# Two transformer blocks on one core: the end of block 2 and its queries by token halves, from whole fp32 weights

## The chip, the cores and the metric

One core of a Trainium2 chip runs the whole program in one launch. The metric is device time in microseconds (us); lower is better. Before the change it is 1579.8 us, the median of three runs (1579.7 to 1580.3). Engines are named as the profile names them: PE (TensorE, the matrix engine), DVE (VectorE), ACT (ScalarE), POOL (GpSimd), SP (SyncE, which here only issues transfers). PSUM is the memory that PE writes, in eight banks.

## The reference, cut to what matters

The input has 256 tokens of width 1024. A first block is computed and then this second block, of which only the end is touched:

```python
merged = g[:, :, 0, :] * (y_a @ w_a_out) + g[:, :, 1, :] * (y_b @ w_b_out)
h = h + merged @ w_o
hn = rms_norm(h, norm2_g)
q = (hn @ wq).reshape(b, s, 8, 2, 128)                     # 8 heads, two halves of 128
sub = einsum('bshpd,hpnd->bshpn', q, subkeys)              # 128 keys for each half
s_top, i_top = top_k(sub, 16)
best, pos = top_k(s_top[..., 0, :, None] + s_top[..., 1, None, :], 16)
expert = the pair of keys that pos names                   # 16 of 16384 experts, per head
gate = softmax(best)
# for each token, over 8 heads * 16 experts = 128 rows of u_tab and v_tab:
a = gelu(hn . u_tab[expert]);   h = h + sum(gate * a * v_tab[expert])
```

All is fp32. The 256 tokens are two halves of 128. For each half and each of 128 (head, rank) places, one row of 2048 floats (u and v side by side, 8 KB) is fetched for each of 128 tokens: 256 gathers of 1.05 MB, 268.4 MB in all.

## The kernel before, in words

Every engine has a program of its own, in a fixed order written out by small planners; semaphores join them. Activations stand with features on partitions and tokens along the columns.

**Weights.** SP loads 512 KB tiles (128 x 1024 floats) into `ring`, eight slots. A split makes two fp32r parts of each: ACT casts the high part (L1025), DVE subtracts for the low one (L1411), into `WR`. PE then does three matmuls of 256 columns for each block of 128 x 128 weights (L585 to L587 in `three`), 24 for a tile of eight blocks.

**The end of block 2.** `SEC` ends with tiles `g`, `wa` (4 tiles, y_a @ w_a_out) and `wb` (4 tiles, y_b @ w_b_out). DVE joins them with the gates (L1987; L1996 and L1999), ACT, POOL and DVE split the merged rows, `wo` takes 8 tiles, DVE adds each into the residual `XT` (L2134), ACT and DVE make and split the next block's input. Then `PEER`, the list that `peer_order` returns, is followed by all engines: the queries `wq` 0 and 1 (head 0), their products with the subkeys (`sub`, L965), the norm, four transposes of h (`turn_h`, L992), and the routing of head 0 (`route`, DVE from L2148 to L2226), which gives the first gather indices at L2180. The queries of heads 1 to 7 follow on PE before any of the gathered rows is used.

**The gather phase.** POOL issues the gathers (L2343), DVE takes each row's dot product with hN (L2248), ACT does gelu, the gate and a diagonal matrix (L1386, L1390, L1396), PE multiplies the v part by that diagonal into PSUM (L1005, two matmuls of 512 columns for a gather). Work goes by pairs of gathers, pair c = 0 to 127, the first 64 for the first token half. Beside the pairs, each head's routing is done in steps 0 to 4, one for a pair. There are 17 gather buffers of 8 KB for each partition: 7 early ones, then `ring`, `WF` (the place of `WR`) and `HF` as the weights leave them. A gather into a buffer waits until PE has used the row that stood there.

Of the kernel before, what the change touches and what calls it, by code (L numbers as in the profile page):

```python
# [234 lines left out]
def peer_order(early, late):  # L235

    out = [("query", 0), ("sub", 0), ("query", 1), ("sub", 1), ("norm",)] + [("turn_h", t, h) for t in range(2) for h in range(2)]
    out += [("route", 0, 0, 2), ("route", 0, 0, 3)]
    for hd in range(1, 8):
        out.append(("queries", hd))  # L240
        if hd == 1:
            out.append(("route", 0, 0, 4))
        if hd >= 3:
            out.append(("route", 0, 1, hd - 3))
    work = [("route", t, hd, p) for t in range(2) for hd in range(8) for p in range(5)][10:]
    routed, buf, use = {(0, 0), (0, 1)}, {}, {}

    def more():
        if work:
            out.append(work.pop(0))  # L250
            if out[-1][3] == 3:
                routed.add(out[-1][1:3])

    free = list(range(early + late))
# [9 lines left out]
    for c in range(128):  # L264
        t, k0 = divmod(2 * c, 128)
        while (t, k0 // 16) not in routed:
            more()
        out.append(("gather", t, k0))
        out.append(("dot", t, k0))
        if c == 40:  # L270
            out.extend([("turn_y", i // 2, i % 2) for i in range(4)])
        if c % 8 < 5:
            more()
        out.append(("second", t, k0))
        if c == 67:
            out.append(("finish", 0))
    out.append(("finish", 1))
# [2274 lines left out]
```

## Time and profile before

| | |
|---|---|
| median of 3 runs | 1579.8 us |
| profiled execution: its span, first to last instruction | 1577.3 us |
| outside the span, against the median | 2.5 us |
| PE busy | 1418.1 us (90%) |
| DVE busy | 1121.3 us (71%) |
| ACT busy | 618.1 us (39%) |
| POOL busy | 403.3 us (26%) |
| gathers (queue 0 with 29 MB of other loads) | 298.08 MB |
| loads issued by SP | 136.62 MB |

The span is the time that the table's busy shares refer to; a busy PE is not PE at its peak. The share of the DMA engines is given by stretch; over a whole kernel made of unlike stages its mean says little.

### The profile page before, as it was taken

To read this page: it belongs to the slowest core of one execution; us is meant where nothing else is said; L and a number is where in the kernel's file an instruction comes from. 1 tells how busy PE (TensorE), PEld (TensorE's weight loads), DVE (VectorE), ACT (ScalarE), POOL (GpSimd) and SP (SyncE) were. 2 spreads that over 40 slices of the span, in tenths; PEclk is the share of its full clock that TensorE was granted. 3 is DMA by queue.
4 is the path that set the end of the run, shared out by engine and by line. 5 is a ranking of instruction groups with operands and counts; after the bars stand their busy time and mean duration, and the time that the engine had idled before them with its cause. 6 is when DMAs were issued, how large, how long until landed. Compare 5 with 4: busy or idle time off the path is not lost.

```text
span 1577.3 us, 19688 instructions
## 1 busy us (share of the span) xinstructions
PE 1418.1 (90%) x7237; PEld 1050.6 (67%) x7237; DVE 1121.3 (71%) x2287; ACT 618.1 (39%) x1353; POOL 403.3 (26%) x385
## 2 busy tenths in 40 slices
PE   8899999999999999999999998888887777777777
PEld 6688888889888999999889994333333333333322
DVE  3876775557876687777898778677777666666754
ACT  4222122213566444445565654333333333333322
POOL 0000010001200100011006236544454444444440
PEclk9999999999999999999999999999999998999999
DMA  8754585445642366555545589999999999999996
GB/s 323 272 191 143 167 287 191 159 138 171 209 147 67 121 201 187 170 176 170 160 134 163 197 330 401 420 421 422 422 421 422 420 422 421 421 422 421 422 422 282
DMA packets 86191, 435.95 MB, mean 276 GB/s; under 512 B 9488, under 2 KB 13584, under 8 KB 53072
## 3 DMA queue, kind: packets, MB, share of 16 engines
q0 software_dynamic: 45024, 298.08, 46.9%
q1 hardware_dynamic: 41072, 136.62, 26.8%
q8 instruction: 58, 0.95, 0.2%
q14 instruction: 37, 0.30, 0.1%
HBM read 433.61 MB, written 1.05 MB: 276 GB/s over the span
## 4 chain that ended last, share of the span: by engine, by line
PE 63%; DMA 15%; DVE 15%; ACT 4%; issue 1%; POOL 1%; SPq 0%; ACTq 0%; DVEq 0%; POOLq 0%
PE ps L585 15%; PE ps L586 15%; PE ps L587 15%; PE ps L1005 13%; DMA HF<-in_puv,AB 8%; DMA WF<-in_puv,AB 4%; DMA work<-in_puv,AB 2%; DVE WR L1411 2%; DVE work L2248 1%; PE ps L623 1%; DVE HF L2248 1%; PE ps L764 1%; ACT L1386 1%; DVE ring L2248 1%; ACT WR L1025 1%
## 5 line engine op out<-in xcount | busy, mean ns | idle before, releaser
L585 PE MATMUL ps<-HR,WR 128*128 128x256 f32 (+2 forms) x1224 | 389.1, 318 | 8.5 <-DVE WR L1411 6.9
L586 PE MATMUL ps<-HR,WR 128*128 128x256 f32 (+2 forms) x1224 | 384.4, 314 | 0.0
L587 PE MATMUL ps<-HR,WR 128*128 128x256 f32 (+2 forms) x1224 | 384.4, 314 | 0.0
L1411 DVE TENSOR_TENSOR WR<-ring,WR 128x1024 fp32r<-128x1024 f32 (+1 forms) x245 | 285.6, 1172 | 118.7 <-ACT WR L1025 117.2
L1025 ACT CAST WR<-ring 128x1024 fp32r<-128x1024 f32 (+1 forms) x245 | 241.8, 993 | 291.7 <-PE ps L587 291.6
L585 PEld LDWEIGHTS ps<-HR,WR 128*128 128x128 f32 x1224 | 233.7, 191 | 26.1 <-issue 7.3
L586 PEld LDWEIGHTS ps<-HR,WR 128*128 128x128 f32 x1224 | 233.8, 191 | 14.0 <-issue 0.2
L587 PEld LDWEIGHTS ps<-HR,WR 128*128 128x128 f32 x1224 | 233.6, 191 | 14.0
L585 PE MATMUL ps<-AR,WR 128*128 128x256 f32 (+1 forms) x535 | 165.4, 309 | 0.9 <-DVE AF L1818 0.9
L586 PE MATMUL ps<-AR,WR 128*128 128x256 f32 (+1 forms) x535 | 164.9, 308 | 0.0
L587 PE MATMUL ps<-AR,WR 128*128 128x256 f32 (+1 forms) x535 | 164.9, 308 | 0.0
L1005 PE MATMUL ps<-HF,AB 128*128 128x512 f32 x252 | 121.0, 607 | 35.2 <-ACT AB L1396 35.2
L1005 PE MATMUL ps<-work,AB 128*128 128x512 f32 x128 | 84.5, 797 | 74.7 <-ACT AB L1396 74.7
L1005 PE MATMUL ps<-ring,AB 128*128 128x512 f32 x256 | 119.0, 616 | 6.0 <-ACT AB L1396 6.0
L1005 PE MATMUL ps<-WF,AB 128*128 128x512 f32 x256 | 113.5, 594 | 3.8 <-ACT AB L1396 3.8
L2248 DVE CUSTOM_DVE_ANT_0 WF<-WF,AF 128x1024 f32<-128x1024 f32 x64 | 77.4, 1224 | 55.6 <-DMA WF<-in_puv,AB 55.6
L2276 POOL DMA_DIRECT2D AB<-in_w_adaT x56 | 29.8, 532 | 336.3 <-DVE Mr L1422 236.5
L1386 ACT ACTIVATE AB<-AB 128x2 f32<-128x2 f32 x129 | 25.8, 200 | 228.7 <-DVE AB L2248 228.5
L2248 DVE CUSTOM_DVE_ANT_0 HF<-HF,AF 128x1024 f32<-128x1024 f32 x63 | 76.6, 1221 | 49.6 <-DMA HF<-in_puv,AB 49.6
L1005 PEld LDWEIGHTS ps<-HF,AB 128*128 128x128 f32 x252 | 46.2, 191 | 96.2 <-ACT AB L1396 48.0
L1005 PEld LDWEIGHTS ps<-work,AB 128*128 128x128 f32 x128 | 29.6, 245 | 118.6 <-ACT AB L1396 87.1
L585 PEld LDWEIGHTS ps<-AR,WR 128*128 128x128 f32 x535 | 102.9, 192 | 5.9 <-DVE AF L1818 1.0
(335 smaller groups left out, 2245.3 us busy)
## 6 DMA issues: line engine op xcount, KB each, us to landing
AB<-in_w_adaT POOLq DMA_DIRECT2D x56, 512.0 KB, 4.6
ring<-in_f1i SPq DMA_DIRECT2D x44, 512.0 KB, 4.6
ring<-in_f2i SPq DMA_DIRECT2D x44, 512.0 KB, 3.6
ring<-in_w SPq DMA_DIRECT2D x29, 512.0 KB, 3.5
ring<-in_f1o SPq DMA_DIRECT2D x21, 512.0 KB, 3.9
ring<-in_f2o SPq DMA_DIRECT2D x16, 512.0 KB, 3.6
ring<-in_wq SPq DMA_DIRECT2D x16, 512.0 KB, 4.4
ring<-in_w_ada SPq DMA_DIRECT2D x12, 512.0 KB, 9.1
```

The costliest lines, as they stand in the source:

```text
L585: e.matmul(o, l[0], r[0], start=first, stop=False)
L586: e.matmul(o, l[0], r[1], start=False, stop=False)
L587: return e.matmul(o, l[1], r[0], start=False, stop=last)
L623: x = e.matmul(o[0:2, 128 * which:128 * which + 128], scv[:, k, :], w[:, k, :], start=k == 0, stop=k == 7)
L764: x = e.matmul(o, PT[:, s[1] % 4, k, :], kvN[:, k, 128 + 64 * (hd % 2):192 + 64 * (hd % 2)], start=k == 0, stop=k == 3)
L1005: x = e.matmul(psum[ab + h][:, :], D[:, nd % 8, :], gbuf[n][:, 1024 + 512 * h:1536 + 512 * h], start=k == 0, stop=k == 127)
L1025: e.copy(WS[:, m % NSP, 0, 0:nk * cols], ring[:, ring_of(m) % NS, 0:nk * cols]).then_inc(s_hi, 1)
L1386: e.activation(w_, w_, ACT.Gelu_apprx_tanh).then_inc(*ac.to("gelu", t_, ks[0]))
L1411: e.tensor_tensor(WS[:, m % NSP, 1, 0:nk * cols], ring[:, ring_of(m) % NS, 0:nk * cols], WS[:, m % NSP, 0, 0:nk * cols].bitcast(F32), ALU. ...
L2248: e.tensor_tensor_reduce(u_, u_, hN[:, t_, :], 1.0, 0.0, ALU.mult, ALU.add, av[:, t_, k:k + 1]).then_inc(*dv.to("dot", t_, k))
L2276: e.dma_start(AB[:, 3072 + 1024 * s_:4096 + 1024 * s_], T["w_adaT"][i]).then_inc(s_a[s_], 16)
```

## The change

`peer_order` is rewritten and takes over the end of block 2. The tiles of `wb`, `wo` and `wq` (28) are no longer split: they are loaded whole as fp32 into `ring`, `WF` and `HF` (24 places, the last four `wq` tiles reuse four) and multiplied in fp32, one matmul for each 128 x 128 block. `wb`, `wo` and queries 0 and 1 are done for the first 128 tokens; then the first head is routed and the gathers begin. The second half of `wb`, and queries 2 and 3, stand ahead of the first use of a row; the second half of `wo`, the other queries and the second half's norm and transposes stand among the gather pairs (`beside`), and so do the routings (`choice`). Gather buffers: four early ones, one free after `wb`, and 13 that come free as whole tiles are used up; 18 in all. The residual is added into the PSUM sum by matmuls with the identity (`turn_y`), where it was transposed and added at the end.

```diff
-    work += [("proj", "wa", j) for j in range(4)] + [("proj", "wb", j) for j in range(4)]
+    work += [("proj", "wa", j) for j in range(4)]
...
+RAW = [("wb", c) for c in range(4)] + [("wo", d) for d in range(8)] + [("wq", j) for j in range(16)]
...
+def beside():
+
+    at = {1: [("query", 4, 0, 128)], 2: [("query", 5, 0, 128)], 3: [("wo", 1, 0)]}
+    at.update({2 + d: [("wo", 1, d)] for d in range(2, 8)})
+    at.update({10: [("query", 6, 0, 128)], 11: [("query", 7, 0, 128)], 12: [("norm", 1), ("turn_h", 1, 0), ("turn_h", 1, 1)]})
+    at.update({13 + j: [("query", j, 128, 256)] for j in range(4)})
+    at.update({18 + 2 * j: [("query", 4 + j, 128, 256)] for j in range(4)})
+    at.update({17 + 2 * j: [("query", 8 + j, 0, 256)] for j in range(8)})
+    return at
...
+def choice():
+
+    at = {}
+    for hd, c in ((1, 0), (2, 5), (3, 12), (4, 20), (5, 26), (6, 32), (7, 38)):
+        at.update({c + p: ("route", 0, hd, p) for p in range(5)})
...
+    for c in range(4):
+        out += [("wb", 0, c), ("wb out", 0, c)]
+    for d in (0, 2, 3, 4, 5, 6, 7):
+        out += [("wo", 0, d)] + [("wo out", 0, x) for x in ((0, 1) if d == 0 else (d,))]
+    out += [("first",), ("query out", 0, 0, 128), ("query out", 1, 0, 128), ("sub", 0), ("sub", 1), ("norm", 0),
+            ("turn_h", 0, 0), ("turn_h", 0, 1), ("route", 0, 0, 2), ("route", 0, 0, 3), ("route", 0, 0, 4)]
+    for c in range(4):
+        out += [("wb", 1, c), ("wb out", 1, c)]
+    for j in (2, 3):
+        out += [("query", j, 0, 128), ("query out", j, 0, 128)]
+    extra, routes = beside(), choice()
+    done = {("wb", 1, c): -1 for c in range(4)}
+    for c in range(128):
+        t, k0 = divmod(2 * c, 128)
+        out += [("gather", t, k0), ("dot", t, k0)]
+        out += extra.get(c, [])
+        if c in routes:
+            out.append(routes[c])
...
+        out.append(("second", t, k0))
...
+        gbuf = [work[:, 0:2048], work[:, 2048:4096], AA[:, 2048:4096], AA[:, 6144:8192]]
+        NE = len(gbuf)
+        later = [((("wb", 1, 3),), AA[:, 8840:10888])]
...
+            def whole(key, i, rhs, ks, ready):
+                o = (bank(*key) if ks[0] == 0 else bank_of(*key))[:, 0:rhs[0].shape[1]]
+                q.wait_ge(*raw_in(i))
+                w = raw_at(i).rearrange("p (k c) -> p k c", k=8)
+                for k in ks:
+                    q.wait_ge(*ready(k))
+                    x = e.matmul(o, w[:, k, :], rhs[k], start=k == 0, stop=k == 7)
...
+            for i, (w, n) in enumerate(RAW):
+                s_ = raw_slot(i)
+                if i < 8:
+                    q.wait_ge(s_lo, NW - NS + i + 1)
+                elif i < 16:
+                    q.wait_ge(*mm.at("w", NW - 4 + (i - 8) // 2))
+                elif i < 24:
+                    q.wait_ge(*mm.at("w", NW - 1))
+                else:
+                    q.wait_ge(*mm.at(RAW[s_][0], 1, RAW[s_][1]))
+                e.dma_start(raw_at(i), T[w][n]).then_inc(s_raw[s_], 16)
+                if i == 15:
+                    q.wait_ge(*dv.at("ps", "wa", 3))
+                    e.dma_start(skw, T["sk"]).then_inc(s_k, 16)
```

Where the order moves, on PE before: between the second query's split matmuls and the third's stand the product with the subkeys, the norm and all transposes of h; no row is multiplied before the last query.

```order
5247 L585 MATMUL ps<-HR,WR 128x256
5248 L586 MATMUL ps<-HR,WR 128x256
5249 L587 MATMUL ps<-HR,WR 128x256
5250 L965 MATMUL ps<-XT,AB 128x128
5251 L972 MATMUL ps<-kc,work 128x1
5252 L973 MATMUL ps<-kc,work 128x1
5255 L992 MATMUL ps<-kc,AF 128x128 x16
5256 L585 MATMUL ps<-HR,WR 128x256
```

On PE after, from the last split tile (`wa`, three rows) on: L999 is `wb` (four tiles of 8 matmuls), L980 with `ring` or `WF` is `wo` and then queries 0 and 1, L1017 the products with the subkeys, L1039 the transposes of one half, L1058 the gathered rows.

```order
4912 L628 MATMUL ps<-HR,WR 128x256
4913 L999 MATMUL ps<-AB,ring 128x128 x32
4914 L980 MATMUL ps<-AF,ring 128x128 x32
4915 L980 MATMUL ps<-AF,WF 128x128 x48
4916 L1017 MATMUL ps<-XT,AB 128x128 x2
4917 L1022 MATMUL ps<-kc,AB 128x1 x8
4918 L1039 MATMUL ps<-kc,AF 128x128 x8
4919 L999 MATMUL ps<-AB,ring 128x128 x32
4920 L980 MATMUL ps<-AF,WF 128x128 x16
4922 L1058 MATMUL ps<-work,AB 128x512 x4
4923 L980 MATMUL ps<-AF,HF 128x128 x8
4924 L1058 MATMUL ps<-AF,AB 128x512 x4
```

112 matmuls of 128 columns now stand between the last `wa` tile and the first product with the subkeys; 48 more and then a pair's rows with a tile between pairs follow.

On POOL the gathers, before (the first 17 issues; the names are the buffers' places): seven go out behind one wait, the next ones wait only for weights that leave `ring` and `WF`.

```order
45 L2343 DMA AF<-in_puv,AB 128x2048 [waits pe_group,dve_result]
46 L2343 DMA AF<-in_puv,AB 128x2048
47 L2343 DMA HF<-in_puv,AB 128x2048 x2
48 L2343 DMA work<-in_puv,AB 128x2048 x2
49 L2343 DMA AF<-in_puv,AB 128x2048
50 L2343 DMA ring<-in_puv,AB 128x2048 [waits low_part]
51 L2343 DMA ring<-in_puv,AB 128x2048 [waits low_part,dve_result]
53 L2343 DMA WF<-in_puv,AB 128x2048 [waits pe_group] x4
```

And after: four go out, the fifth waits for DVE (`wb`'s second half), the sixth for PE, and from the seventh on each waits for a row used three pairs earlier.

```order
43 L2344 DMA work<-in_puv,AB 128x2048 [waits pe_group,dve_result]
44 L2344 DMA work<-in_puv,AB 128x2048
45 L2344 DMA AF<-in_puv,AB 128x2048 x2
46 L2344 DMA AF<-in_puv,AB 128x2048 [waits dve_result]
47 L2344 DMA ring<-in_puv,AB 128x2048 [waits pe_group]
48 L2344 DMA work<-in_puv,AB 128x2048 [waits pe_group] x2
49 L2344 DMA AF<-in_puv,AB 128x2048 [waits pe_group] x3
```

The planner's buffer list gives six buffers up to pair 10, a seventh at pair 11, then one more at pairs 13, 19, 21, 24, 26, 30, 31, 32, 37, two at 39 and the last at 40.

## Rows read from the trace of the kernel before

**Rows 1.** The page's slices: 40 equal ones of the span, GB/s moved by DMA.

```profile
GB/s 323 272 191 143 167 287 191 159 138 171 209 147 67 121 201 187 170 176 170 160 134 163 197 330 401 420 421 422 422 421 422 420 422 421 421 422 421 422 422 282
```

**Rows 2.** Windows: length, busy of PE, PEld, DVE, ACT, POOL; PEclk, DMA share, GB/s.

```profile
917.00:945.00 28.00, 28.00 (x236) 28.00 (x235) 20.07 (x46) 14.46 (x23) 9.99 (x9) 1.00 1.00 402
945.00:950.00 5.00, 5.00 (x44) 5.00 (x44) 4.30 (x12) 0.79 (x4) 3.32 (x3) 1.00 0.74 279
960.00:1561.00 601.00, 478.36 (x1063) 204.88 (x1061) 413.61 (x996) 203.20 (x688) 279.02 (x239) 0.93 1.01 421
1561.00:1569.60 8.60, 6.28 (x14) 2.68 (x15) 3.70 (x6) 3.46 (x13) 0.00 (x0) 1.00 0.24 99
```

**Rows 3.** DMA queue of SP's loads between 917 and 960 us.

```profile
q1 hardware_dynamic: 432, 1.57, 9.0%
```

**Rows 4.** DVE timeline, dots near the end; start, duration, [idle before <- releaser].

```profile
1504.10 1.22 DVE L2248 CUSTOM_DVE_ANT_0 work<-work,AF 128x1024 f32<-128x1024 f32 x1 [1.26 <-DMA work<-in_puv,AB]
...
1541.36 1.23 DVE L2248 CUSTOM_DVE_ANT_0 HF<-HF,AF 128x1024 f32<-128x1024 f32 x1 [1.25 <-DMA HF<-in_puv,AB]
...
1569.61 1.23 DVE L2248 CUSTOM_DVE_ANT_0 HF<-HF,AF 128x1024 f32<-128x1024 f32 x1 [1.23 <-DMA HF<-in_puv,AB]
```

**Rows 5.** POOL timeline: the first gather's issue.

```profile
915.12 1.05 POOL L2343 DMA_INDIRECT AF<-in_puv,AB  x1 [14.22 <-DVE AB L2180]
```

**Rows 6.** PE timeline: first matmul of wb, then of wo; the second subkey product.

```profile
866.48 0.28 PE L585 MATMUL ps<-HR,WR 128*128 128x256 f32 x1
...
878.00 0.28 PE L585 MATMUL ps<-AR,WR 128*128 128x256 f32 x1
...
908.42 0.49 PE L965 MATMUL ps<-XT,AB 128*128 128x128 f32 x2 [0.46 <-ACT AB L1032]
```

**Rows 7.** PE timeline: four fp32 matmuls of 128 columns, new weights each, and the next.

```profile
833.25 1.13 PE L934 MATMUL ps<-AB,AF 128*128 128x128 f32 x8 [1.43 <-POOL AF L2309]
834.13 0.36 PE L585 MATMUL ps<-HR,WR 128*128 128x256 f32 x1
```

**Rows 8.** DVE timeline: wo's residual add; head 0's top 16 and routing.

```profile
895.48 0.42 DVE L2134 SCALAR_TENSOR_TENSOR XT<-ps,XT 128x256 f32<-128x256 f32 x1 [0.99 <-PE ps L587]
...
905.42 0.29 DVE L2148 MAX8 AF<-AF 128x8 f32<-128x128 f32 x1
...
907.02 1.21 DVE L1411 TENSOR_TENSOR WR<-ring,WR 128x1024 fp32r<-128x1024 f32 x1
...
910.83 0.14 DVE L1460 TENSOR_SCALAR small<-ps 128x2 f32<-128x2 f32 x1
...
914.67 0.17 DVE L2180 CAST AB<-AF 128x8 uint32<-128x8 f32 x1
```

**Rows 9.** PE timeline: eight records are two gathers' four matmuls; after an idle time.

```profile
1065.55 3.60 PE L1005 MATMUL ps<-AF,AB 128*128 128x512 f32 x8
...
1079.26 3.78 PE L1005 MATMUL ps<-work,AB 128*128 128x512 f32 x4 [4.96 <-ACT AB L1396]
```

**Rows 10.** DMA issues between 945 and 946.5 us: KB, us from issue to landing.

```profile
ring<-in_puv,AB POOLq DMA_INDIRECT x1, 6.0
```

**Rows 11.** All engines, timeline: a pair without a routing step, from dot to PE.

```profile
1545.01 0.08 DVE L2248 DVE_READ_ACCUMULATOR2_ANT AB<- 128x1 f32 x1
...
1546.20 1.98 PE L1005 MATMUL ps<-HF,AB 128*128 128x512 f32 x4 [1.28 <-ACT AB L1396]
```

**Rows 12.** The chain that ended last, in time: a pair with an exp.

```profile
965.03 0.01 DVE AB L2248
...
968.31 1.28 ACT L1386
...
970.67 1.55 PE ps L1005 x3
```

**Rows 13.** ACT timeline: the norm's table load and the transposes' four copies.

```profile
909.23 1.28 ACT L1037 ACT_TABLE_LOAD   x1
...
911.50 2.42 ACT L1376 ACTIVATE AF<-ps,small 128x512 f32<-128x512 f32 x4
```

More of the change, by code:

```diff
@@ L232, in alone @@
     return [(k0,), (k0 + 1,)] if (t, k0) == (1, 126) else [(k0, k0 + 1)]
[L235 to L254, printed above, removed]
+RAW = [("wb", c) for c in range(4)] + [("wo", d) for d in range(8)] + [("wq", j) for j in range(16)]
@@ L262, in peer_order @@
         use[n] = times + 1, (t, k)
[L264 to L277, printed above, removed]
     return out, buf
@@ new lines, in last_use, with both, place @@
+        def last_use(i):
+            w, n = RAW[i]
+            return ("query", n) if w == "wq" else (w, 1, n)
+        def both(at):
+            return tuple(last_use(max(i for i in range(28) if place(i) == (at[0], at[1] + n))) for n in range(2))
+        def place(i):
+            s = raw_slot(i)
+            return ("HF", s - 16) if s > 15 else ("ring", ring_slot(s)) if s < 8 else ("WF", pair_at(s))
+        gbuf = [work[:, 0:2048], work[:, 2048:4096], AA[:, 2048:4096], AA[:, 6144:8192]]
@@ new lines, in program @@
+        NE = len(gbuf)
+        later = [((("wb", 1, 3),), AA[:, 8840:10888])]
+        for i in range(4):
+            later.append((both(("ring", 2 * i)), ring[:, 2 * i:2 * i + 2, :].rearrange("p s c -> p (s c)")))
+            later.append((both(("WF", 2 * i)), WF[:, 2048 * i:2048 * i + 2048]))
+            later.append((both(("HF", 2 * i)), HF[:, 2048 * i:2048 * i + 2048]))
+        later.append((tuple(("query", j) for j in range(16)), AA[:, 4096:6144]))
+        gbuf += [x[1] for x in later]
@@ L530, in program @@
+        NB = len(gbuf)
+        s_g = [sem(f"row_in{i}") for i in range(NB)]
+        PEER, GB = peer_order(NE, [x[0] for x in later])
         NA = 16
@@ L2228, in vector_program @@
             for s in PEER:
[L2229 to L2233 removed]
+                if s[0] == "wb out":
+                    gate_wb(*s[1:])
+                elif s[0] == "wo out":
+                    _, t_, d = s
+                    x_ = XT[:, d, 128 * t_:128 * t_ + 128]
+                    q.wait_ge(*mm.at("wo", t_, d))
+                    q.wait_ge(*po.at("x1", d))
+                    e.scalar_tensor_tensor(out=x_, in0=bank_of("wo", t_, d)[:, 0:128], scalar=0.5, in1=x_, op0=ALU.mult,
+                                           op1=ALU.add).then_inc(*dv.to("ps", "wo", t_, d))
+                    dv.also("x2", t_, d)
                 elif s[0] == "sub":
```

370 lines of the change are left out of this document (161 added, 209 removed).

## Prediction

> **What bounds the kernel now.** I read the slices first: DMA moves 120 to 330 GB/s while the dense stages run, and from the 25th slice to the last but one 401 to 422 [rows 1]. The windows say it sharply: from 960 to 1561 us the DMA engines are busy all the time at 421 GB/s, while PE is busy 478 us of 601, DVE 414, ACT 203 and POOL 279 [rows 2]. So the last 650 us are a stream of bytes, and the end comes when the last row has landed. The dots near the end each wait for their row and come 2.48 us apart (15 steps from 1504.10 to 1541.36), the last at 1569.61 [rows 4]; 7.7 us of dot, gelu, matmul, copy and store follow to the span's end. The stream begins when head 0 has been routed: POOL issues the first gather at 915.12, released by the index cast on DVE [rows 5], and bytes flow from about 917.
>
> An account of 917.0 to 1569.6 in time that 421 GB/s would need: lost are 28 x (1 - 402/421) = 1.3 us at the start, 5 x (1 - 279/421) = 1.7 at 945 to 950, 0.2 up to 960, and 8.6 x (1 - 99/421) = 6.6 at the end, where a few DMA engines finish after the others [rows 2]. So 3.2 us are starvation, 6.6 the drain, and 642.8 are bytes, 270.6 MB: 268.4 of gathers, 1.57 of late `wq` tiles [rows 3], the rest the first half's output and small change. Ahead of 917 the bound is PE: it has no gap from `wb` (866.48) to `wo` (878.00) and to query 0, and the time of a split tile is 11.52/4 = 2.88 us [rows 6].
>
> **The start of the stream.** Between `wa` and the first subkey product stand 14 tiles before and 14 now. Before, the second product starts at 908.42 [rows 6]. Now each tile is 8 fp32 matmuls of 128 columns. The nearest row: four such with new weights each start at 833.25, the next instruction at 834.13, so 0.22 us each, 1.76 a tile [rows 7]; 14 tiles take 24.6 us. From 866.48 PE is through at 891.1. The merged rows are ready in time (two DVE operations on 256 elements at 0.42 for each `wb` tile [rows 8], against 1.76 on PE); the last h block is covered by ten matmuls of the two queries (2.2 us against two operations of about 0.4). The tail then serializes: before, the first top-16 was made beside query 1; now both products come within 0.7 us. DVE starts at about 892.0 and takes 1.6 for each (905.42 to 907.02), so 895.2, then from the norm to the cast 4.2 (910.83 to its end at about 915.0) [rows 8]: 899.5. The first gather is issued at 899.55, **15.6 us earlier**, bytes from 901.4.
>
> The weights don't hold this up: the first eight whole tiles go by the same low-part gates as before, the next eight as `wa`'s tiles end up to 866.5, and subkeys and eight more, 5.2 MB, take 13 us and are in by about 881.
>
> **The bytes.** Four `wq` tiles (2.1 MB) reuse `wo`'s places and load among the gathers; before it was 1.57 MB. The stream is 271.1 MB, 644.0 us at 421: **+1.2**. The drain of 6.6 stays. With no starvation at all the last row would land at 901.4 + 644.0 + 6.6 = 1552.0, 17.6 us earlier than 1569.6; that is 15.6 + 3.2 - 1.2. What the few buffers starve is to be put back.
>
> **Starvation, x.** Six buffers are three pairs. One turn of a buffer: PE done, 0.1 to POOL, 6.0 from issue to landing on a nearly empty queue [rows 10], 2.5 for its partner, 1.2 dot, 1.2 from the dot to PE [rows 11], 1.72 for its matmuls (3.44 a pair: eight records are 3.60 with the pipeline's end [rows 9]): 12.7 us. DMA needs 6 x 2.485 = 14.9 for six, so the turn alone doesn't starve. PE does nearly: a pair is 3.44 + 1.76 = 5.2 us against DMA's 4.97.
> The first turn: DVE, after the index, does the rest of the first routing (about 4 us, as much again as from the norm to the cast, then 2 waiting for exp with its table load) and `wb`'s second half (eight operations of 0.42, overlapping, 2.9), and starts the dots at about 908.8, though the row is there at 905.5. PE has idled and its first row ends near 915.8 (914.2 at the higher clock, up to 917 at the lower: after 4.96 us of idle, four records took 3.78 us, not 1.88 [rows 9]). Gather 6 can then move bytes at 918.1; gathers 0 to 5 are through at 916.3. Start gap 1.8.
> From there gather pair p, in a place used k = p - buffers/2 earlier, is late by 1.8 + PE's work in pairs 1 to k, less DMA's time for the pairs and 5.0 for the four tiles; with the buffer list this is 11.7 + work(k) - 4.97 p. Checkpoints:
> p = 10, k = 7: 7 x 3.44 + 8 tiles x 1.76 + 0.45 = 38.6, so 0.6 us.
> p = 18, k = 14 (8 buffers): 14 x 3.44 + 14 x 1.76 + two subkey products 0.9 + the second half's norm and transposes 1.7 (my estimate) = 75.4. Pair 12 also has a chain of two table loads (1.28 each) and two copies of 0.6 [rows 13] on ACT before its gelu, about 6.2 us where PE has 1.7 of work: +4.5. So 79.9, and 2.1 us.
> p = 28, k = 22 (12 buffers), with three queries of 256 columns (3.44 each): 127.0, so -0.5.
> It hovers at nothing for 25 pairs, so stalls of PE count in full. A pair with exp has 5.6 us from last dot to PE (965.03 to 970.67) and not 1.2 [rows 12]. DVE's residual add behind it ties DVE to PE in pairs 3 to 9; there I put 1.0 (pair 3, two tiles cover it), 2.8 (pair 8) and 0.7 (top-16 in pair 6): 4.5. In all 2.1 + 4.5 = 6.6, **x = 7**. From pair 30 on there are 13 to 18 buffers and PE needs 3.44 of 4.97: nothing more.
> Bounds of x: 1 (higher clock at the first row, all stalls hidden) and 16 (every turn of three pairs in the first eleven is 18.5 us, the 12.7 with an exp's 4.4 and more beside, so 3.6 too long, 13 in all, and a start gap of 3).
>
> **The sum.** The last row lands at 1552.0 + 7 = 1559.0, 10.6 earlier. The tail is the same work (two copies from PSUM where two additions were). Span 1577.3 - 10.6 = 1566.7; the profile is 2.5 below the median, so 1579.8 - 10.6 = 1569.2, and I say **1569**.
>
> **Rivals.**
> (a) The stream is starved far more, x of 10 to 16, 1572 to 1578: three pairs of buffers can't hide the routing. One mechanism of it: a table switch holds ACT for twice its record of 1.28 us; the four on the path of pairs 3, 8 and 12 then cost 5.1 more, x is 12 and the time 1574; of the chance of (a) I give it 0.03, since the exp pair's chain goes on after one record's length [rows 12]. This is what the Trainium skill's page ScalarE: Activation LUTs, What ACT_TABLE_LOAD costs, counts: 2.66 us for each switch, load and drain. By that figure it would be 4 x 1.38 = 5.5 us and 1574.7. For (a) otherwise: little slack in the count, and DVE has 2.4 us of dots, about 2 of routing and 0.4 of adds in each 4.97. Against: turn 12.7 against 14.9.
> (b) It is hardly starved, x under 4, 1563 to 1566: the four late tiles fill the holes, and DVE and ACT run ahead of PE.
> (c) Slower: an fp32 matmul of 128 columns with new weights costs its two weight loads. A load's record is 0.19 us, so 0.38 for each of the 112 matmuls, 18 us in all; the first gather would be 2.4 us later than before, the tiles among the pairs would be 3.0 us, and the time 1587 or more. Against it: 0.22 [rows 7], though only over four in a row. It decides from (10.6/112) + 0.22 = 0.31 us on.
> (d) The change doesn't act: the first gather is bound by something other than PE. The gapless PE chain speaks against; then 1580.
>
> **Chances.** Forecast (x from 4 to 10, 1566 to 1572): 0.52. (b) 0.17, (a) 0.20, (c) 0.06, (d) 0.05. The range 1563 to 1577 holds (b), the forecast and nearly all of (a), 0.86. A change under 0.2% (3.2 us) can't be told from none: faster 0.84 (all but the end of (a), (c) and (d)), same 0.07, slower 0.09.
>
> **What would show it.** The whole tiles 1.76 us apart on PE; first gather near 899.5; the last dot near 1559; GB/s of 421 from about pair 30, and between 905 and 1050 windows below 421 that add to 7 us, the first near 916, others at pairs 8 to 18; `wq`'s last four loads among the first gathers. Wrong it is if the tiles are slower, if POOL waits long for rows in the first eleven pairs, or if the dip in GB/s goes on past pair 30.

## The result, and the profile after

The changed kernel takes 1577.98 us in the median of 20 runs, the kernel before 1579.78 in 20; the ratio is 0.9987, 95% interval 0.9981 to 0.9993. That is 1.8 us less where 10.6 were forecast, and 0.1% is less than the 0.2% that the prediction named as the least that can be told from none; the interval leaves out 1 all the same, so a small gain is there. The profiled execution of the changed kernel has a span of 1578.0 us; it took 1580.1 us, 2.1 above the median.

Two stretches make the account: from `wb`'s first matmul to the first gather's issue, and from there to the last dot.

Timelines of PE, POOL and DVE, after (start, duration, idle time before and its releaser):

```profile
869.04 7.31 PE L999 MATMUL ps<-AB,ring 128*128 128x128 f32 x64
876.19 7.31 PE L980 MATMUL ps<-AF,ring 128*128 128x128 f32 x64
...
894.67 0.46 PE L1017 MATMUL ps<-XT,AB 128*128 128x128 f32 x2 [0.22 <-ACT AB L1085]
...
902.22 1.05 POOL L2344 DMA_INDIRECT work<-in_puv,AB  x1 [37.60 <-DVE AB L2185]
...
1570.32 1.22 DVE L2258 CUSTOM_DVE_ANT_0 ring<-ring,AF 128x1024 f32<-128x1024 f32 x1 [1.23 <-DMA ring<-in_puv,AB]
```

The first stretch was 915.12 - 866.48 = 48.6 us [rows 5, 6]; it is now 902.22 - 869.04 = 33.2. That is 15.5 us less. The second was 1569.61 - 915.12 = 654.5 [rows 4, 5]; it is now 668.1, 13.6 more. The difference of the two, 1.9 us, is close to the 1.8 of the medians. `wb` itself starts 2.6 us later in this execution than in that of before [rows 6], which is why this execution is no faster than before's; the kernels below that share all work up to there issue their first gather anywhere between 898.9 and 902.8, so this is the spread of one execution.

The page's slices, after (GB/s moved by DMA), answer to [rows 1]: the 24th to 26th slice are at 371, 381 and 353.

```profile
GB/s 313 263 209 130 169 279 210 153 139 166 218 147 68 118 191 185 171 171 183 156 137 183 226 371 381 353 421 421 422 421 422 421 422 422 421 422 421 421 422 283
```

Windows, after (length; busy of PE, PEld, DVE, ACT, POOL; PEclk, DMA share, GB/s), answer to [rows 2]:

```profile
902.00:925.00 23.00, 18.26 (x102) 13.19 (x102) 17.24 (x52) 5.68 (x19) 10.64 (x10) 0.93 0.91 358
925.00:930.00 5.00, 5.00 (x25) 3.09 (x24) 4.83 (x16) 2.61 (x6) 2.44 (x3) 1.00 0.95 313
930.00:940.00 10.00, 7.50 (x45) 5.40 (x44) 5.74 (x16) 5.09 (x17) 2.23 (x3) 1.00 0.99 374
940.00:950.00 10.00, 10.00 (x47) 6.23 (x46) 4.09 (x9) 2.83 (x10) 3.63 (x4) 1.00 0.93 355
950.00:960.00 10.00, 8.86 (x44) 5.82 (x43) 8.98 (x32) 3.13 (x12) 5.18 (x4) 1.00 1.02 424
960.00:970.00 10.00, 5.39 (x24) 3.46 (x23) 8.50 (x23) 5.84 (x17) 4.03 (x3) 0.91 0.99 399
970.00:980.00 10.00, 10.00 (x41) 5.86 (x41) 4.34 (x8) 2.56 (x10) 3.95 (x4) 0.92 0.85 309
980.00:990.00 10.00, 10.00 (x47) 6.18 (x45) 3.06 (x6) 2.98 (x8) 5.00 (x5) 1.00 0.96 392
990.00:1000.00 10.00, 7.01 (x30) 4.37 (x30) 6.22 (x23) 5.54 (x15) 1.65 (x2) 0.83 0.81 339
1000.00:1010.00 10.00, 10.00 (x49) 6.42 (x48) 9.66 (x28) 3.16 (x9) 5.09 (x5) 1.00 0.66 234
1010.00:1562.00 552.00, 463.38 (x1188) 218.78 (x1186) 366.69 (x888) 185.02 (x629) 242.61 (x220) 0.94 1.01 421
1562.00:1570.30 8.30, 6.27 (x14) 2.69 (x15) 3.70 (x6) 3.22 (x12) 0.00 (x0) 1.00 0.23 97
```

From 1010 us on the stream is full. Ahead of that each window loses its length times (1 - GB/s / 421). From 904.1, when bytes flow, to 925 that is 1.4 us; from 925 to 950, where pair 3 with head 1's exp stands, 4.0; from 950 to 970 0.4; from 970 to 990, after pair 8 with head 2's exp, 3.4; from 990 to 1010, around pair 12 with the second half's norm, 6.4. In all 15.6 us, where the prediction put 7.

A second execution of the same kernel says which of these shares are steady. Its windows:

```profile
904.00:925.00 21.00, 16.45 (x87) 11.41 (x86) 16.15 (x48) 6.65 (x22) 9.80 (x9) 0.92 0.95 368
925.00:950.00 25.00, 22.95 (x115) 15.11 (x114) 15.69 (x43) 10.15 (x33) 8.41 (x8) 1.00 0.99 396
950.00:970.00 20.00, 14.80 (x62) 8.82 (x62) 15.65 (x48) 9.06 (x28) 8.36 (x7) 0.94 1.01 419
970.00:990.00 20.00, 20.00 (x97) 13.02 (x96) 7.51 (x15) 4.87 (x15) 10.29 (x9) 0.97 0.90 345
990.00:1010.00 20.00, 17.02 (x69) 9.98 (x68) 16.88 (x51) 10.10 (x26) 6.94 (x6) 0.91 0.74 286
```

They lose 2.6, 1.5, 0.1, 3.6 and 6.4 us, 14.2 in all. What is lost after pair 8 and around the norm is nearly the same in both; how the loss ahead of 970 us falls on the start and on pair 3 is not.

What stands behind the largest of them, the norm's, in the timelines of ACT, DVE, PE and POOL of the first execution:

```profile
986.38 1.28 ACT L1090 ACT_TABLE_LOAD   x1
...
991.22 0.16 DVE L1494 TENSOR_SCALAR small<-ps 128x1 f32<-128x1 f32 x1 [5.89 <-PE ps L1022]
...
991.49 1.21 DVE L2258 CUSTOM_DVE_ANT_0 work<-work,AF 128x1024 f32<-128x1024 f32 x1
...
991.61 0.20 ACT L1090 ACTIVATE small<-small 128x1 f32<-128x1 f32 x1 [3.94 <-DVE small L1502]
991.90 1.26 ACT L1412 ACTIVATE AF<-ps,small 128x512 f32<-128x512 f32 x2
993.18 1.28 ACT L1420 ACT_TABLE_LOAD   x1
...
995.54 3.64 PE L1058 MATMUL ps<-ring,AB 128*128 128x512 f32 x4 [2.98 <-ACT AB L1430]
...
1001.68 1.16 POOL L2344 DMA_INDIRECT work<-in_puv,AB  x1 [9.73 <-DVE AB L2258]
```

DVE stands for 5.9 us in front of the norm's sums, though the next row has landed: its dot at 991.49 follows without idle time. Only then come ACT's root, its two copies, the table load and the gelu, and PE is idle for 3 us; POOL's next gather waits 9.7: the matmuls that free its buffer are the next row's on PE, from 999.02 on.

One turn of a buffer, on POOL, DVE, DVE (the partner's dot), PE and POOL again, after:

```profile
937.89 0.94 POOL L2344 DMA_INDIRECT work<-in_puv,AB  x1 [6.99 <-PE ps L1058]
...
946.58 1.21 DVE L2258 CUSTOM_DVE_ANT_0 work<-work,AF 128x1024 f32<-128x1024 f32 x1
...
949.91 1.22 DVE L2258 CUSTOM_DVE_ANT_0 work<-work,AF 128x1024 f32<-128x1024 f32 x1 [2.11 <-DMA work<-in_puv,AB]
...
952.24 3.70 PE L1058 MATMUL ps<-work,AB 128*128 128x512 f32 x8 [0.23 <-ACT AB L1430]
...
954.50 1.93 POOL L2344 DMA_INDIRECT work<-in_puv,AB  x1 [2.55 <-PE ps L1058]
```

That is 16.6 us, one of the shorter turns here (they go up to 21.2 ahead of the seventh buffer); the prediction worked out 12.7, with 6.0 from issue to landing [rows 10] where 8.7 pass here to the dot, and 2.5 for the partner where it is 3.3.

### The profile page after: what moved, and what is told of

Read it like the earlier page. It is cut to its first block, busy times and chain, and to the rows that moved or that the text cites. A ratio compares the mean times of both kernels' runs of the same rounds, so it can differ in the third digit from the quotient of the medians.

```text
span 1578.0 us, 19887 instructions
## 1 busy us (share of the span) xinstructions
PE 1437.4 (91%) x7373; PEld 1069.4 (68%) x7373; DVE 1082.8 (69%) x2267; ACT 592.5 (38%) x1339; POOL 380.1 (24%) x376
## 4 chain that ended last, share of the span: by engine, by line
PE 65%; DVE 17%; DMA 12%; ACT 4%; issue 1%; POOL 0%; SPq 0%; ACTq 0%; DVEq 0%; POOLq 0%
PE ps L1058 16%; PE ps L626 14%; PE ps L627 13%; PE ps L628 13%; DMA WF<-in_puv,AB 9%; PE ps L980 4%; DVE WR L1445 2%; DMA AF<-in_puv,AB 1%; ACT L1420 1%; DVE AF L2258 1%; DVE ring L2258 1%; PE ps L664 1%; DVE WF L2258 1%; DVE HF L2258 1%; DMA ring<-in_w_adaT 1%
## 5 line engine op out<-in xcount | busy, mean ns | idle before, releaser
L626 PE MATMUL ps<-HR,WR 128*128 128x512 f32 (+2 forms) x1064 | 344.1, 323 | 8.8 <-DVE WR L1445 7.8
L627 PE MATMUL ps<-HR,WR 128*128 128x512 f32 (+2 forms) x1064 | 339.8, 319 | 0.0
L628 PE MATMUL ps<-HR,WR 128*128 128x512 f32 (+2 forms) x1064 | 339.6, 319 | 0.0
L1445 DVE TENSOR_TENSOR WR<-ring,WR 128x1024 fp32r<-128x1024 f32 (+1 forms) x217 | 251.1, 1164 | 112.4 <-ACT WR L1078 112.3
L626 PEld LDWEIGHTS ps<-HR,WR 128*128 128x128 f32 x1064 | 203.3, 191 | 26.2 <-issue 8.2
L627 PEld LDWEIGHTS ps<-HR,WR 128*128 128x128 f32 x1064 | 203.4, 191 | 14.1 <-issue 0.2
L628 PEld LDWEIGHTS ps<-HR,WR 128*128 128x128 f32 x1064 | 203.3, 191 | 13.9
L1058 PE MATMUL ps<-AF,AB 128*128 128x512 f32 x264 | 132.1, 631 | 34.0 <-ACT AB L1430 34.0
L626 PE MATMUL ps<-AR,WR 128*128 128x256 f32 (+1 forms) x471 | 147.7, 314 | 2.4 <-DVE AF L1852 2.4
L628 PE MATMUL ps<-AR,WR 128*128 128x256 f32 (+1 forms) x471 | 147.1, 312 | 0.0
L627 PE MATMUL ps<-AR,WR 128*128 128x256 f32 (+1 forms) x471 | 147.1, 312 | 0.0
L1058 PE MATMUL ps<-ring,AB 128*128 128x512 f32 x200 | 105.6, 655 | 24.2 <-ACT AB L1430 24.2
L1058 PEld LDWEIGHTS ps<-AF,AB 128*128 128x128 f32 x264 | 50.1, 200 | 96.4 <-issue 48.0
L1058 PE MATMUL ps<-work,AB 128*128 128x512 f32 x152 | 80.0, 657 | 31.8 <-ACT AB L1430 31.8
L1058 PE MATMUL ps<-WF,AB 128*128 128x512 f32 x224 | 103.8, 598 | 4.5 <-ACT AB L1430 4.5
L2344 POOL DMA_INDIRECT AF<-in_puv,AB x66 | 77.3, 1171 | 117.4 <-PE ps L1058 111.1
L1058 PE MATMUL ps<-HF,AB 128*128 128x512 f32 x184 | 90.8, 623 | 12.0 <-ACT AB L1430 12.0
L2258 DVE CUSTOM_DVE_ANT_0 AF<-AF 128x1024 f32<-128x1024 f32 x66 | 80.2, 1221 | 25.8 <-DMA AF<-in_puv,AB 25.6
L1456 DVE CUSTOM_DVE_ANT_0 AB<-AB 128x1024 f32<-128x1024 f32 x80 | 94.4, 1220 | 4.5 <-DMA AB<-in_w_adaT 4.5
```

The costliest lines, as they stand in the source:

```text
L626: e.matmul(o, l[0], r[0], start=first, stop=False)
L627: e.matmul(o, l[0], r[1], start=False, stop=False)
L628: return e.matmul(o, l[1], r[0], start=False, stop=last)
L1058: x = e.matmul(psum[ab + h][:, :], D[:, nd % 8, :], gbuf[n][:, 1024 + 512 * h:1536 + 512 * h], start=k == 0, stop=k == 127)
L1445: e.tensor_tensor(WS[:, m % NSP, 1, 0:nk * cols], ring[:, ring_of(m) % NS, 0:nk * cols], WS[:, m % NSP, 0, 0:nk * cols].bitcast(F32), ALU. ...
L1456: e.tensor_tensor_reduce(o, src, sbc[:, s, :], 1.0, 0.0, ALU.mult, ALU.add, Mr[:, i, s:s + 1]).then_inc(*dv.to("ada row", i, s))
```

## The experiments

The theory behind them at first was coupling: DVE and ACT take PE's tiles in their fixed order, and where PE is late with one, the dots of rows that have landed stand behind it. The rivals: six buffers alone, PE's load, the late `wq` loads, the table loads. The ratio is of medians over 2 to 20 executions of each kernel. "Stretch" is from the first gather's issue to the last dot in one profiled execution, and the last column says how far that execution's whole time lay from its kernel's median; the run of the changed kernel once more (below) says how far a stretch can be trusted.

| kernel | ratio to before, 95% | first gather | stretch | execution less median |
|---|---|---|---|---|
| before | | 915.12 | 654.5 | |
| changed | 0.9987 [0.9981, 0.9993] | 902.22 | 668.1 | +2.1 |
| changed, again | 0.9984 [0.9974, 0.9993] | 902.06 | 667.2 | +0.9 |
| norm in pair 24 | 0.9989 [0.9980, 0.9999] | 898.93 | 665.9 | -4.6 |
| adds a pair later | 0.9983 [0.9973, 0.9992] | 901.08 | 667.7 | +0.3 |
| no exponential | 0.9956 [0.9939, 0.9972] | 901.17 | 664.3 | +1.1 |
| before, six buffers | 1.0779 [1.0760, 1.0797] | 916.09 | 778.8 | +1.1 |
| before, changed's buffers | 1.0210 [1.0195, 1.0225] | 916.59 | 687.3 | +0.6 |
| light tiles | 0.9969 [0.9957, 0.9982] | 899.20 | 662.8 | -2.7 |
| before, eight buffers | 1.0216 [1.0197, 1.0234] | 916.55 | 685.8 | -1.6 |
| rows one at a time | 0.9988 [0.9978, 0.9997] | 902.76 | 667.9 | +2.1 |
| last wq loads late | 1.0001 [0.9992, 1.0010] | 901.76 | 671.5 | +3.2 |
| query 4 ahead | 0.9985 [0.9977, 0.9994] | 899.88 | 667.9 | 0.0 |
| gates from tanh | 0.9979 [0.9970, 0.9987] | 901.07 | 663.9 | -1.7 |
| all moved | 0.9967 [0.9955, 0.9979] | 902.06 | 665.1 | +0.7 |
| norm taken apart | 0.9957 [0.9944, 0.9971] | 900.41 | 662.3 | -0.7 |
| all moved, norm apart | 0.9935 [0.9921, 0.9948] | 901.13 | 659.9 | 0.0 |
| the same, adds later | 0.9923 [0.9910, 0.9937] | 902.63 | 658.9 | +2.3 |

**The changed kernel once more.**

> The changed kernel once more, for the spread of one execution's stretch from first gather to last dot (668.1 before) and of the first gather's time (898.9 to 902.8 over the six kernels that have the same work up to there).

The stretch is 667.2 beside 668.1, so a part of 1 us in one execution says nothing, and one of 2 little.

**The norm in pair 24.**

```diff
-    at.update({10: [...], 11: [...], 12: [("norm", 1), ("turn_h", 1, 0), ("turn_h", 1, 1)]})
+    at.update({10: [...], 11: [...]})
+    at[24] = at[24] + [("norm", 1), ("turn_h", 1, 0), ("turn_h", 1, 1)]
```

> The second half's norm and transposes move from pair 12 to pair 24. In the changed kernel 668.1 us pass from the first gather's issue to the last dot; in its trace DVE's norm waits 5.9 us for PE in pair 12 (991.22) and the bytes fall to 234 GB/s between 1000 and 1010. Coupling (DVE and ACT wait in order for PE's tiles, and the dots of rows that have landed stand behind): by pair 24 there are more buffers, the hole at 1000 to 1010 and the 9.7 us wait ahead of the gather at 1001.68 go; about 7 us less, 661 from first gather to last dot, 1571 us. Six buffers and PE's load alone: the work is the same and only moved, at most 2 us less (666 to 668), 1576 to 1578.

The stretch is 2.2 us less, between the two, but this execution was 4.6 us faster than its kernel's median and the ratio doesn't differ from the changed kernel's: no gain is shown. The hole at pair 12 went and a new one came at pair 24: from 990 to 1010 the stream moves 422 GB/s (287 in the changed kernel), but 350 from 1060 to 1070, where DVE waits 9.3 us for the norm's sums. More buffers don't cure it.

**The residual adds one pair later.**

```diff
         out += [("gather", t, k0), ("dot", t, k0)]
+        for s in extra.get(c - 1, []):
+            if s[0] == "wo":
+                out += [("wo out", 1, x) for x in ...]
```

> In the second half DVE's residual add of each wo tile, and ACT's half copy and square behind it, stand one pair later, behind the next pair's dots; PE's order is the same. Coupling: DVE's waits of 5.1, 2.6 and 6.9 us at these adds go, the dots of landed rows run ahead; about 4 us less (664 from first gather to last dot, 1574 us). Six buffers and PE's load alone: PE has the same work in the same order, so no change (668, 1578).

A miss for coupling: 0.4 us. The waits of 5.1 and 2.6 us are gone and the one of 6.9 is 4.9, and yet nothing is gained. DVE now waits for rows at the place of the first two, in this kernel's timeline:

```profile
944.80 1.23 DVE L2259 CUSTOM_DVE_ANT_0 work<-work,AF 128x1024 f32<-128x1024 f32 x1 [3.59 <-DMA work<-in_puv,AB]
```

So these waits of DVE were not what held the stream up there.

**No exponential.**

```diff
-e.activation(gate[...], best[:, 8 * t_ + hd, :], ACT.Exp,
+e.activation(gate[...], best[:, 8 * t_ + hd, :], ACT.Identity,
```

> This kernel leaves out the exponential of the gates' softmax (the same instruction copies instead), so that ACT switches no function table between gelu and exp among the pairs. Coupling: each exp pair's chain is 2 x 1.28 us shorter, at pairs 3 and 8 it counts in full, about 4 us less (664 from first gather to last dot, 1574). Six buffers and PE's load alone: 0 to 1 less. The changed kernel's late weight loads as the cause: 0.

3.8 us less, and a ratio of 0.9956, 4.9 us under the changed kernel's with intervals that don't meet. The exp pairs' table switches count.

**Before with six buffers, with the changed kernel's supply, and with eight.**

```diff
-    free = list(range(early + late))
+    free = list(range(6))
```

> The kernel before, with only six gather buffers throughout and its own order (no dense tiles among the pairs but the queries). Before, 654.5 us pass from the first gather's issue to the last dot. If six buffers alone starve the stream, the first 50 pairs lose as much as the changed kernel does in its first 18 (14 us or more): 670 or more, and over 1595 us. If they starve only where DVE and ACT wait for PE's tiles: only the exp pairs lose, one to three us each for 15 of them at most, so under 655 + 25, with windows free of exp at 420 GB/s.

> The kernel before with its own order and its own dense work, but with the changed kernel's supply of gather buffers: six from the start, a seventh from pair 8, an eighth from pair 10, then one each from pairs 15, 17, 20, 21, 24, 25, 26 and 30. The last experiment found 778.8 us from first gather to last dot with six throughout, 124 more than before, and about 350 GB/s where the stream is steady. Theory now: three pairs of buffers can't keep the queue full (one turn there took 15.0 us from 1499.76 to 1514.74), whatever stands beside; then here 8 pairs of 5.0 us at 350 of 421 GB/s lose 8 us and the next seven with seven or eight buffers some 2 to 4 more, 654.5 + 11 = 665.5, 1591 us. Coupling with the dense tiles as the cause: under 654.5 + 4, 1583 us.

> The kernel before with eight buffers throughout instead of six or its own sixteen. With the rate set by buffers over their turn: six gave 350 GB/s, a turn of 18.0 us for 6 x 1.05 MB; eight with the same turn would be above 421, so the stream is full but for exp pairs: 654.5 + 5 to 20. With a turn that grows with the number on the queue: 390 to 400 GB/s, 654.5 + 35 to 50.

Six buffers alone cost 124 us, against coupling's limit of 25. A window of its steady part, and one turn of a buffer in the timelines of POOL, DVE (the row's dot and its partner's), PE and POOL again:

```profile
1400.00:1500.00 100.00, 69.46 (x142) 28.88 (x143) 59.09 (x145) 29.24 (x100) 39.11 (x33) 0.88 0.87 346
```

```profile
1499.76 1.48 POOL L2343 DMA_INDIRECT HF<-in_puv,AB  x1 [8.68 <-PE ps L1005]
...
1505.60 1.22 DVE L2248 CUSTOM_DVE_ANT_0 HF<-HF,AF 128x1024 f32<-128x1024 f32 x1 [5.17 <-DMA HF<-in_puv,AB]
...
1509.42 1.23 DVE L2248 CUSTOM_DVE_ANT_0 HF<-HF,AF 128x1024 f32<-128x1024 f32 x1 [2.59 <-DMA HF<-in_puv,AB]
...
1511.77 5.40 PE L1005 MATMUL ps<-HF,AB 128*128 128x512 f32 x8 [3.70 <-ACT AB L1396]
...
1514.74 1.74 POOL L2343 DMA_INDIRECT HF<-in_puv,AB  x1 [5.43 <-PE ps L1005]
```

The window is at 346 GB/s with no dense tile beside the pairs. PE is idle between pairs, its granted clock is 0.88 of full, and after 3.7 us of idle time eight records take 5.40 us and not the 3.60 of [rows 9]. The turn shown, 15.0 us, is one of the shorter ones: between 1380 and 1540 us they go from 11.7 to 23.5, and at 346 GB/s six rows take 18.2 us, where a full stream needs 14.9. The other two kernels carry a confound that I had not seen: in before's order the first rows' matmuls stand behind the queries of all heads, so a small supply runs dry at once. From 940 to 960 us the one with the changed kernel's supply moves 1 GB/s, the one with eight 69. That alone is 20 and 17 us of their 33 and 31, and both forecasts, 11 and at most 20 or 50, miss or hit for a reason they didn't name. Past it the supply of six to eight still moves 299 to 347 GB/s in three of the four windows from 960 to 1050, 13.7 us lost without the changed kernel's tiles, where coupling allowed 4 in all; eight buffers hold 401 to 415 from 1100 on.

**Light tiles.** `continue` for seven of the eight matmuls of each tile beside the pairs.

> The changed kernel with seven of the eight matmuls left out of each whole tile that stands among the pairs (wo's second half, queries 4 to 15 and queries 0 to 3 of the second half; the result is not the reference's). PE is idle for most of what these tiles took (1.76 us each), every wait and every other operation stays. If PE's load starves the stream: 6 us or more less than 668.1, 661. If the buffers' turn alone does: 1 to 3 less, 666, and PE's clock may even fall, as it idles more.

The stretch is 662.8, nearer to PE's load (5.3 less) than to the buffers' turn; the ratio of 0.9969 puts the gain at 2.8 us, so its size is open. The clock fell to 0.80 from 925 to 950 us, where it had been 1.00, so part of what the lighter tiles gave was taken back.

**Rows one at a time.**

```diff
-    ... if (t, k0) == (1, 126) else [(k0, k0 + 1)]
+    ... if (t, k0) == (1, 126) or (t == 0 and k0 < 24) else [(k0, k0 + 1)]
```

> The changed kernel with the rows of the first twelve pairs weighted one at a time: ACT's gelu and gate product, and with them PE's matmuls, wait for one row's dot and not for both, so that a buffer comes free 2.5 to 3.8 us earlier. If the turn of six buffers starves the stream: a turn of about 18 us becomes 15 in the first twelve pairs, 668.1 less 5 to 8, 661.5, 1571.5 us. If PE's and DVE's work beside the pairs does: no change, 668, or one more for ACT's additional operations, 1578.

A miss: 0.2 us. But the edit didn't shorten the turn as expected: the gathers issued at 916.51 to 928.71 have their buffers again 21.4 to 23.5 us later, where it was 20.2 to 21.2, and those from 937.95 to 946.00 after 16.1 to 17.2, where it was 16.6 to 18.1. PE takes the rows behind a tile, and behind the exp either way. So waiting for the partner isn't what the turn hangs on, and whether the turn of six buffers sets the loss is not tested by this kernel.

**The last wq loads late.** One more wait, on row 35, ahead of them on SP's queue.

> The changed kernel with its last four wq loads (2.1 MB) held back until row 35 has been weighted, when there are ten buffers. If these loads take the gathers' place on the DMA engines while six buffers feed them: 3 us or more less than 668.1 from first gather to last dot. If they fill holes that the buffers leave: the holes now stay empty and the bytes come later on a full queue, 668.1 + 2 to 5, 671, 1581 us.

3.4 us more, and 342 and 344 GB/s in the two windows from 925 to 975 where the changed kernel has 354 and 373: the loads fill holes and don't make them. The two windows of this kernel:

```profile
925.00:950.00 25.00, 22.55 (x111) 14.70 (x110) 16.04 (x45) 10.74 (x34) 7.46 (x9) 1.00 0.89 342
950.00:975.00 25.00, 20.72 (x86) 12.65 (x86) 15.48 (x45) 8.86 (x27) 8.11 (x8) 0.86 0.92 344
```

This gives the first part of the loss a second reading. With the loads out of the way the changed kernel's gathers move at the rate of the kernel before with six buffers and no tiles at all, 346 GB/s. At 345, the 60 us up to the seventh buffer (issued at 964.22) would lose 10.8 us; the four tiles that fill holes give 5.0 of them back, and 5.8 are left, which is what the windows up to 970 show (1.4 + 4.0 + 0.4; 4.2 in the second execution). So ahead of 970 us the turn of six buffers alone would account for the loss, without the tiles beside them (pairs with an exp are in the 346 GB/s too).

**Query 4 ahead of the pairs.**

```diff
-    for j in (2, 3):
+    for j in (2, 3, 4):
         out += [("query", j, 0, 128), ("query out", j, 0, 128)]
```

> The changed kernel with query 4 placed ahead of the first pair, where PE is idle for 4.6 us (909.3 to 913.9), and query 5 one pair earlier. If a share of the starvation is PE's load and its lower clock at the first rows (8 records 5.2 us at 913.91): 1.8 us of tile and some of 1.6 us of clock less, 668.1 - 2.5 = 665.6, 1575.5 us. If only the buffers' turn counts: the turn holds PE's tile too, so about 1 less.

The first eight records take 3.67 us, after 5.21, but the stretch is 667.9. The expectation of 2.5 missed; that what is gained ahead of the long chains is lost again in front of them is a reading, not shown.

**Gates from tanh.**

```diff
-e.activation(gate[...], best[...], ACT.Exp, bias=..., scale=..., accum_out=...)
+e.activation(gate[...], best[...], ACT.Tanh, bias=..., scale=0.5)      # and on DVE (1 + a) / (1 - a), sum
```

> The changed kernel with the gates' exponential made from tanh, (1 + tanh(x/2)) / (1 - tanh(x/2)): the same softmax by another formula, four more small operations on DVE for each head and no function table load if tanh and gelu share a table. Leaving the exponential out gave 664.3, 3.8 less. If the two loads of 1.28 us at each exp pair are what that gave: 3 to 4 less here too, 664.5, 1574.5 us. If not, 668 or more, for DVE's operations.

663.9, as with no exponential at all (664.3), though DVE has four more operations. By the ratio, 0.9979, the gain is only 1.3 us and its interval overlaps the changed kernel's, so the 4.2 of this one execution are not secured. ACT's timeline holds no table load between these:

```profile
907.63 1.28 ACT L1420 ACT_TABLE_LOAD   x1
981.22 1.28 ACT L1090 ACT_TABLE_LOAD   x1
```

In the changed kernel four stand between the same two places (926.45, 933.27, 961.38, 966.37). The Trainium skill's page ScalarE: Activation LUTs, section Table sets: the hidden batching unit, says to group calls by table set and not by function; the trace agrees, with tanh beside this kernel's gelu.

**All moved.** Queries 4 and 5 ahead of the first pair, `wo`'s second half from pair 1, queries up to 7 two pairs earlier, norm in pair 24, gates from tanh.

> The changed kernel with everything that takes work or waits from the pairs with few buffers: queries 4 and 5 ahead of the first pair, wo's second half and queries up to 7 two pairs earlier, the second half's norm in pair 24, gates from tanh. If the sources add up (norm late gave 2.2, no exponential 3.8, an eighth of PE's tiles 5.3 of which half are moved here to idle time): 668.1 - 8 = 660, 1570 us. If six buffers alone set the loss, whatever stands beside: 664 or more.

665.1. Windows and timelines say why: from 925 to 975 it moves 412 and 408 GB/s (of the 412, 81 are the late `wq` tiles; the gathers in six buffers have 330), and then the norm takes 7.7 us between 1050 and 1100. The window, and DVE's and POOL's rows in it:

```profile
1060.00:1070.00 10.00, 6.58 (x15) 3.18 (x15) 8.25 (x20) 5.34 (x15) 0.94 (x1) 0.66 0.61 251
```

```profile
1060.03 0.16 DVE L1496 TENSOR_SCALAR small<-ps 128x1 f32<-128x1 f32 x1 [9.42 <-PE ps L1024]
...
1068.40 0.94 POOL L2356 DMA_INDIRECT work<-in_puv,AB  x1 [9.42 <-PE ps L1060]
```

Behind 1060.03 six dots follow one another without idle time: the rows had been waiting.

**The norm taken apart.**

```diff
+        if c == 13:
+            out.append(("norm out", 1))          # DVE's reciprocal, ACT's root
+        if c == 15:
+            out += [("turn_h out", 1, 0), ("turn_h out", 1, 1)]
...
-                elif s[0] == "norm":
+                elif s[0] == "norm out":
                     root(("wo", s[1]), rt_[:, s[1]:s[1] + 1])
```

> The changed kernel; in the second half's norm only PE's sums stay in pair 12, while DVE's scaling and reciprocal and ACT's root stand behind pair 13's work, the transposes come in pair 14 and their copies behind pair 15. PE's order of tiles is the same otherwise. If the norm's price is that DVE waits in order for PE while landed rows stand behind (5.9 us at 991.22 in the changed kernel, 9.3 and 9.4 in the two kernels that have it in pair 24, with 251 GB/s behind it): 668.1 - 4 to 7, 662.5 us from first gather to last dot, 1572.5 us. If its price is the table loads and PE's work: the loads stay on ACT, 667 to 668.

662.3, 5.8 less, and 1573.2 us where the changed kernel takes 1578.1 on the same chip. Timelines of DVE and ACT, norm taken apart:

```profile
992.70 0.14 DVE L1500 TENSOR_SCALAR small<-ps 128x1 f32<-128x1 f32 x1
...
994.51 1.28 ACT L1095 ACT_TABLE_LOAD   x1
995.80 0.20 ACT L1095 ACTIVATE small<-small 128x1 f32<-128x1 f32 x1
996.02 1.28 ACT L1426 ACT_TABLE_LOAD   x1
```

DVE no longer waits there, and both table loads are still on ACT, one beside the other: it was the order, not the loads. The gain holds in the medians too, 4.9 us on one chip, with intervals of the ratios that don't meet. From 990 to 1010 the stream moves 385 GB/s, after 287, which is 4.7 us of the 5.8.

**All moved, norm apart; and the same with the adds later.**

> The kernel with everything moved and tanh (665.1 from first gather to last dot, of which 7.7 are lost between 1050 and 1100, around the norm in pair 24), with the norm taken apart as in the kernel ahead of this one, DVE's and ACT's part behind pair 25, transposes in 26. DVE's wait as the norm's price: the stream is near 421 GB/s there, 658.5, 1569 us. Otherwise 665.

> The kernel with everything moved, tanh and the norm taken apart, and wo's residual adds of the second half one pair later, behind the next dots. Alone on the changed kernel that lag gave 0.4 us. If DVE's waits in order are the common cause it gives 1 to 3 here, where the exp pairs no longer hide it: 656.5, 1567 us. If PE's load and six buffers are what is left: 658.5.

Windows of the first of the two:

```profile
1050.00:1100.00 50.00, 50.00 (x190) 32.38 (x189) 33.22 (x89) 16.79 (x56) 25.37 (x22) 1.00 1.01 420
```

The hole is gone: 659.9 and 1570.5 us. DVE still waits 5.9 us for PE at the norm there, but ACT's root and copies no longer stand in the same chain, PE has no gap in these 50 us, and thirteen buffers cover the rest. So a wait of DVE alone is not the price, as with the adds; the chain from it through ACT back to PE is. The second gives 658.9 and 1568.7 us, a ratio of 0.9923 to before; the 1.0 us between the two is within the spread, and their intervals overlap. Both beat the changed kernel (1578.1) and the kernel before (1580.2) on the same chip. Of the 7 us or so that it still loses, 3.2 lie at the start (326 GB/s from 902 to 925, without the 2 us ahead of the first byte), 2.6 from 925 to 1010 (408 GB/s) and 1.4 from 1010 to 1050 (406).

## Why the prediction was wrong

- **What bounds it, and the start of the stream: right.** A whole half tile takes 7.15/4 = 1.79 us (869.04 to 876.19 for four), where 1.76 was taken from [rows 7]; fourteen take 25.0. The first gather comes 15.5 us earlier in the count from `wb`, forecast 15.6. Rival (c), a tile bound by its weight loads, is excluded, and so is (d).
- **The bytes: right.** 2.10 MB of SP's loads among the gathers, 421 GB/s from 1010 on, and a drain of 8.3 x (1 - 97/421) = 6.4 us, forecast 6.6.
- **Starvation, x = 7: wrong, and the step that failed.** Measured 15.6, by places: start 1.4 (forecast 1.8), pair 3 with what follows 4.0 (1.0), pairs 6 and 8 3.4 (0.7 + 2.8), 0.4 between them, and the norm in pair 12 6.4, where only 0.3 was left of it (2.1 at the checkpoint of pair 18 less the start's 1.8). The norm is thus 6.1 of the 8.6 us that were missed. Its stall was put at 4.5 us, not far from the 5.8 that taking it apart gave. But it went into "11.7 + work(k) - 4.97 p", where the fourteen turns' slack swallowed it. The formula has one server, PE, that catches up over a whole round of buffers. The chain DVE, ACT, PE has no such slack: POOL issues nothing between 991.01 and 1001.68, and the stream falls to 234 GB/s in the window after. Taking the norm apart gave 5.8 us (4.9 in the medians), which is shown. Leaving out the exponential, and with it the table switches, gave 3.8 (4.9). What else was missed lies ahead of 970 us: 5.8 us (4.2 in the second execution) where 2.8 were forecast. Whether it is due to the exp pairs' chains, PE's tiles (light tiles gave 5.3, or 2.8 by the ratio) or the turn of six buffers is open, and so is whether these parts add up.
- **Pair 3.** "Two tiles cover it" was wrong: PE is through with them and idle for 2.5 us before the exp pair's rows at 935.63, DVE then waits 5.1 us for the tile behind those rows (its residual add at 941.15), and the next two dots follow the add without idle time.
- **The turn of 12.7 us: too short.** In the changed kernel the gathers issued up to 944.84 have their buffers again after 15.5 to 21.2 us, all above the 14.9 that a full stream needs. "The turn alone doesn't starve" is refuted for the kernel before: with six buffers and no tiles it lost 124 us. A lone gather's 6.0 us isn't what a gather takes when others are on the queue. How much of the 8.6 us this error cost stays open, since no kernel shortened the turn by itself.
- **Rivals.** What happened is (a) by its number, x between 10 and 16, at 0.20, and by its general reason (three pairs of buffers can't hide the routing) in part; not by the one mechanism that was written out for it: the table loads keep ACT for their record of 1.28 us (load at 994.51, root at 995.80, next load at 996.02), so no second 1.28 stands behind any. The Trainium skill's page ScalarE: Activation LUTs, section What ACT_TABLE_LOAD costs, counts 2.66 us a switch and would have given 1574.7; the trace here disagrees, as two loads and a root between them fit in 2.8 us. The sum with the measured x, 1552.0 + 15.6, puts the last row at 1567.6 and the time at 1577.8. The range ended at 1577, where x is 14.8: the bound of 16 had been worked out and was then cut off.

## What to carry to other kernels

Where few buffers feed a stream, a chain through several engines that also serve the stream can count in full at its place, as the norm's did (6.4 us, forecast 0.3); don't let the average slack over a round of buffers pay it back. The length of a wait in the trace isn't its price, though: waits of 5.1 and 2.6 us in front of the adds went away and gave 0.4. Check a turn of the buffers, with others on the queue, against bytes in flight over the full rate. Before costing tiles "among" the transfers, write down for each helper engine what stands behind its wait for the tile, and put the reader of a tile's result behind the next transfers' work: PE's part may stay, the readers' part moves. And if a worked-out bound of an unknown lies outside the range, widen the range.

## What the runs showed of the hardware

PE's clock comes down where PE is given less to do, and takes back part of what was saved: with the tiles made light, the granted clock fell from 1.00 to 0.80 between 925 and 950 us. At full clock, the level of 2.4 GHz, eight records of a pair take 3.60 us; after idle times of 3.7 and 4.6 us they took 5.40 and 5.21, part of them at the lower level of 1.2 GHz (in the changed kernel the granted clock is 0.50 from 913.9 to 916.4 us).

Six buffers of 1 MB aren't enough for this stream when each row passes DVE, ACT and PE before its buffer is free: 339 to 384 GB/s in the page's slices from 1022 us to the last but one, against 420 to 422 with sixteen, and eight give 401 to 415. At turns of 18.2 us on average it is the turn, not the number alone, that sets this.
